# Conditioning of a hybrid decoder step: from split fp32r products to unsplit fp32 on four column tiles

**Trace summary.** The page is one execution under the profiler, slowest core; times in us unless marked ns, Lnnn a source line. Parts: engine busy times, 40 slices in busy tenths (PEclk is TensorE's granted clock), DMA queues, the critical chain, the costliest instruction groups (busy, mean ns, idle before and its releaser), DMA issues.

```text
span 2098.3 us, 39047 instructions
## 1 busy us (share of the span) xinstructions
PE 2017.3 (96%) x15100; PEld 1930.8 (92%) x15100; DVE 801.4 (38%) x1860; ACT 1008.1 (48%) x1546; POOL 1341.5 (64%) x561
## 2 busy tenths in 40 slices
PE   7999989998999999999999989999999999999997
PEld 4599989997998988989899989999999999999996
DVE  7846535443535454354434042332112222122212
ACT  6844336644445445464543355554344443344432
POOL 0076646664665656566687757777777777777763
PEclk9999999999999999999999999999999999999998
DMA  9966334443675766657685434444454544444442
GB/s 381 362 233 205 131 102 146 142 168 126 212 250 180 240 212 205 237 186 246 223 241 185 155 125 163 169 162 168 164 167 165 165 166 164 168 163 169 162 163 78
DMA packets 128708, 390.80 MB, mean 186 GB/s; under 512 B 27522, under 2 KB 36162, under 8 KB 127938
## 3 DMA queue, kind: packets, MB, share of 16 engines
q1 hardware_dynamic: 107440, 370.11, 51.8%
q10 hardware_dynamic: 21138, 18.90, 2.9%
HBM read 380.00 MB, written 8.88 MB: 185 GB/s over the span
## 4 chain that ended last, share of the span: by engine, by line
PE 88%; DVE 4%; ACT 2%; DMA 2%; issue 1%; POOL 1%; DVEq 1%; ACTq 0%; SPq 0%; PEldq 0%; POOLq 0%
PE bank L2167 24%; PE bank L2168 24%; PE bank L2172 24%; PE bank L2126 3%; PE bank L2122 2%; PE bank L2518 1%; PE bank L2510 1%; PE bank L2521 1%; DMA raw_c<-in_stream 1%; PE bank L2614 1%; PE bank L2199 1%; ACT hi_a L722 1%; DMA raw_b<-in_stream 1%; PE bank L2593 1%; POOL rest_a L682 1%
## 5 line engine op out<-in xcount | busy, mean ns | idle before, releaser
L682 POOL TENSOR_TENSOR rest_a<-raw_a,hi_a 128x1024 fp32r<-128x1024 f32 x209 | 507.0, 2431 | 341.9 <-ACT hi_a L722 341.8
L2167 PE MATMUL bank<-h_hi,hi_a 128*128 128x288 f32 x1592 | 439.0, 302 | 9.0 <-ACT hi_a L722 8.2
L2168 PE MATMUL bank<-h_lo,hi_a 128*128 128x288 f32 x1592 | 432.1, 297 | 0.0
L722 ACT ACTIVATE hi_a<-raw_a 128x1024 fp32r<-128x1024 f32 x254 | 267.1, 1057 | 315.3 <-PE bank L2172 258.5
L2167 PEld LDWEIGHTS bank<-h_hi,hi_a 128*128 128x128 f32 x1592 | 302.4, 190 | 13.1 <-issue 9.8
L2168 PEld LDWEIGHTS bank<-h_lo,hi_a 128*128 128x128 f32 x1592 | 303.1, 190 | 0.4
L682 POOL TENSOR_TENSOR rest_a<-raw_a,hi_b 128x1024 fp32r<-128x1024 f32 x92 | 222.6, 2420 | 124.8 <-ACT hi_b L722 124.8
L2172 PE MATMUL bank<-h_hi,rest_a 128*128 128x288 f32 x1656 | 253.6, 295 | 0.3
L2172 PEld LDWEIGHTS bank<-h_hi,rest_a 128*128 128x128 f32 x1656 | 231.7, 189 | 1.5 <-POOL rest_a L682 1.5
L682 POOL TENSOR_TENSOR rest_b<-raw_b,hi_a 128x1024 fp32r<-128x1024 f32 x74 | 179.2, 2422 | 78.1 <-ACT hi_a L722 78.1
L2167 PE MATMUL bank<-h_hi,hi_b 128*128 128x288 f32 x776 | 212.8, 300 | 1.8 <-DVE pd L1793 1.8
(11 more groups left out here) (499 smaller groups left out, 4365.9 us busy)
## 6 DMA issues: line engine op xcount, KB each, us to landing
raw_a<-in_stream SPq DMA_DIRECT2D x423, 512.0 KB, 3.4
raw_b<-in_stream SPq DMA_DIRECT2D x167, 512.0 KB, 3.3
raw_c<-in_stream SPq DMA_DIRECT2D x94, 512.0 KB, 3.3
st<-in_state ACTq DMA_DIRECT2D x16, 512.0 KB, 5.6
out_state_s<-st ACTq DMA_DIRECT2D x8, 512.0 KB, 5.6
x<-in_x SPq DMA_DIRECT2D x2, 1152.0 KB, 10.7
x<-in_x ACTq DMA_DIRECT2D x2, 1152.0 KB, 6.7
kt_c<-in_ck SPq DMA_DIRECT2D x16, 128.0 KB, 3.2
```

The lines of the kernel that those rows point to most:

```text
L682: nc.gpsimd.tensor_tensor(rest[r], raw[r], w_hi[q].bitcast(f32), ALU.subtract).then_inc(lo_ready, 1)
L722: A_(w_hi[q], raw[r], ACT.Copy).then_inc(hi_ready, 1)
L2167: MM(banks[c][:, 0:N], w_, hi_of(k), start=(first and k == 0), stop=False)
L2168: ins = MM(banks[c][:, 0:N], w_, lo_of(k), start=False, stop=False)
```

**Timings so far.**

| | before |
|---|---|
| time, median of 3 runs (lowest to highest) | 2102.48 us (2096.34 to 2104.65) |
| profiled execution, its time / its span | 2100.14 us / 2098.3 us |
| mean granted TensorE clock | 0.983 |
| busy: PE / DVE / ACT / POOL | 2017.3 (96%) / 801.4 (38%) / 1008.1 (48%) / 1341.5 us (64%) |
| chain that ended last: PE / DVE / ACT / DMA | 88% / 4% / 2% / 2% |
| DMA queue 1: packets, MB, share of 16 engines | 107440, 370.11 MB, 51.8% |
| DMA queue 10: packets, MB, share of 16 engines | 21138, 18.90 MB, 2.9% |

**Reference program.**

```python
ada = jnp.dot(jax.nn.silu(c), p["w_ada"]) + p["b_ada"]        # 9 rows (1 prompt, 8 samples) x 2048 @ 2048 x 12288
sh1, sc1, gt1, sh2, sc2, gt2 = jnp.split(ada[:, None, :], 6, axis=-1)
h = _rmsnorm(x, p["g_norm1"]) * (1.0 + sc1) + sh1
# h @ w_in, then branch A (gated delta rule) and branch B (sparse attention)
mix = (jax.nn.sigmoid(gate_gdn) * jnp.dot(o_gdn, p["w_gdn_out"])
       + jax.nn.sigmoid(gate_dsa) * jnp.dot(o_dsa, p["w_dsa_out"]))
x = x + gt1 * jnp.dot(mix, p["w_o"])
h2 = _rmsnorm(x, p["g_norm2"]) * (1.0 + sc2) + sh2            # then the ConvFFN, x += gt2 * ffn
```

**Modification.** Every conditioning slot is multiplied unsplit, in fp32, from the raw buffer. The four matmuls of a slot write four column tiles of one bank (output partitions 0, 32, 64, 96). In the first stage the four tiles take the four contraction tiles of a slot, and the product that turns the result (`turn`) adds the four up. In the mixed stage a slot holds one contraction tile of four neighbouring column groups: the load gathers it from four slots of the stream in runs of 1 KB (`load_four`), 16 such slots finish four groups at once, and there are 8 copies instead of 32. VectorE makes no rests any more, GpSimd those of the dense slots alone. In the mixed stage the raw ring has 6 buffers instead of 5 and the ring of hi parts 2 instead of 3; ScalarE makes the hi part of the next dense slot, where it was two slots of either kind ahead. `FILL` begins with a dense slot, and the conditioning slots weigh half as much when the fills are laid into the positions. A `drain` of VectorE is added in step 20 of the delta rule.

```diff
-RAW, RAW_I, RAW_M, RAW_A = 8, 6, 5, 4
-RING, RING_I, RING_A = 4, 3, 2
+RAW, RAW_I, RAW_M, RAW_A = 8, 6, 6, 4
+RING, RING_I, RING_M, RING_A = 4, 3, 2, 2
...
-WHOLE = [4 * n + 1 for n in range(4, 16)]
...
-FILL = "AADAADAADAADD" * (ND // 5)
+FILL = "DAADAADAADAAD" * (ND // 5)
...
-ON_DVE = [k == "A" and i % 2 == 1 for k, i in KIND]
-LO_BEFORE = [sum(1 for e in ON_DVE[:j] if e == ON_DVE[j]) for j in range(NFILL)]
-NDVE = sum(ON_DVE)
-A_LAST = [j for j, (k, i) in enumerate(KIND) if k == "A" and i % 4 == 3]
 TB = 4
-TURN_AT = {a + 1: g // TB for g, a in enumerate(A_LAST) if g % TB == TB - 1}
-LOOK = 2
+D_AT = [j for j, (k, _) in enumerate(KIND) if k == "D"]
+A_LAST = [j for j, (k, i) in enumerate(KIND) if k == "A" and i % KT == KT - 1]
+TURN_AT = {a + 1: g for g, a in enumerate(A_LAST)}
...
-    w = {"A": 8 * CT * P, "D": 24 * N}
+    w = {"A": 4 * CT * P, "D": 24 * N}
...
+            def load_four(r, use, at, k):
+
+                sp.wait_ge(raw_free[r], use + 1)
+                sp.dma_start(raw_m[r], A["stream"][ds(at, TB, step=KT // KS), :, k * CT * P:(k + 1) * CT * P].rearrange("s p n -> p s n")).then_inc(raw_in[r], 16)
...
-            for j in range(NFILL):
-                if not ON_DVE[j]:
-                    lo("mix", j)
+            for j in D_AT:
+                lo("mix", j)
...
                 for j in GAPS[p]:
-                    if j + LOOK < NFILL:
-                        hi("mix", j + LOOK)
+                    if KIND[j][0] == "D" and KIND[j][1] + 1 < ND:
+                        hi("mix", D_AT[KIND[j][1] + 1])
...
-                CP(cond_t[q:q + 2 * NCP, :], bank[2][0:2 * NCP, 0:CT * P]).then_inc(cond_cp, 1)
+                if g:
+                    dve.wait_ge(cond_done, 2 * KT // CT + g)
+                CP(cond_t[:, :], bank[2][:, 0:CT * P]).then_inc(cond_cp, 1)
...
                 if k == 20:
                     dve.wait_ge(G["pe"], g_pe(u, "s2"))
+                    dve.drain()
...
-            def cond_slot(name, out, j, s_, i=0, per=0):
-
-                r, _ = raw_at(name, j, i, per)
-                q, n = split_at(name, j, i, per)
-                pe.wait_ge(hi_ready, n + 1)
-                for k in range(KS):
-                    MM(out[0:2 * NCP, 0:CT * P], cact[:, s_ * KS + k, :, :].rearrange("p m n -> p (m n)"), w_hi[q][:, k, :],
-                       start=(s_ == 0 and k == 0), stop=False)
-                wait_rest(name, j, i, per)
-                for k in range(KS):
-                    last = MM(out[0:NCP, 0:CT * P], cact[:, s_ * KS + k, 0, :], rest[r][:, k, :],
-                              start=False, stop=(s_ * KS + k == KT - 1))
-                    if k == 0:
-                        last.then_inc(ring_free, 1)
-                last.then_inc(raw_free[r], 1)
-
-            def whole_slot(n, s_):
+            def cond(n, s_):
 
                 r, use = raw_at("ada1", 4 * n + s_)
+                if s_ == 0:
+                    pe.wait_ge(cond_cp, n + 1)
                 pe.wait_ge(raw_in[r], use * 16 + 16)
                 for k in range(KS):
-                    last = MM(bank[2 * (n % 2)][0:NCP, 0:CT * P], c_f[:, s_ * KS + k, :], raw[r][:, k, :],
-                              start=False, stop=(s_ * KS + k == KT - 1))
+                    last = MM(bank[2 * (n % 2)][32 * k:32 * k + NCP, 0:CT * P], c_f[:, s_ * KS + k, :], raw[r][:, k, :],
+                              start=(s_ == 0), stop=(s_ == KT // KS - 1))
                 last.then_inc(raw_free[r], 1)
 
-            def cond(n, s_):
-
-                if s_ == 0:
-                    pe.wait_ge(cond_cp, n + 1)
-                cond_slot("ada1", bank[2 * (n % 2)], 4 * n + s_, s_)
-
-            def turn(m):
-
+            def cond_four(j, g, k):
+
+                r, use = raw_at("mix", j)
+                if k == 0:
+                    pe.wait_ge(cond_cp, 2 * KT // CT + g + 3)
+                pe.wait_ge(raw_in[r], use * 16 + 16)
+                for q in range(TB):
+                    last = MM(bank[2][32 * q:32 * q + NCP, 0:CT * P], c_f[:, k, :], raw_m[r][:, q, :], start=(k == 0), stop=(k == KT - 1))
+                last.then_inc(raw_free[r], 1)
...
```

More of the change, by code:

```diff
@@ L81 @@
 ADA_GROUP = [n // 2 + (n % 2) * (KT // CT) for n in range(2 * KT // CT)]
-WHOLE = [4 * n + 1 for n in range(4, 16)]
-SPLIT_BEFORE = [j - sum(1 for w in WHOLE if w < j) for j in range(2 * KT // CT * (KT // KS) + 1)]
-NSPLIT = SPLIT_BEFORE[-1]
 SQUARE_AT, RMS_AT, XR_AT, PAIR_AT = 3, 7, 8, 9
@@ L155, in mix_slot @@
     if kind == "A":
-        return BASE["ada2"] + i
+        return BASE["ada2"] + TB * (KT // KS) * (i // KT) + i % KT // KS
     n, s = D_SLOTS[i]
@@ L239, in constants @@
     c["tsel"] = (np.arange(P)[:, None] % NS == np.arange(NS)[None, :]).astype(f)
-    c["folds"] = np.zeros((P, TB, NCP), f)
+    c["folds"], c["fold1"] = np.zeros((P, TB, NCP), f), np.zeros((P, NCP), f)
     for g in range(TB):
-        c["folds"][32 * g:32 * g + 2 * NCP, g] = np.concatenate([np.eye(NCP)] * 2)
+        c["folds"][32 * g:32 * g + NCP, g] = c["fold1"][32 * g:32 * g + NCP] = np.eye(NCP)
     c["eps"] = np.full((P, 1), EPS, f)
@@ L245, in constants @@
     return c
-CONST_SIZE = {"ident": P, "ones": P, "folds": TB * NCP, "eps": 1, "one": 1, "neg": P, "lev": LV * P, "neg_s": P, "lev_s": 2 * P, "pnm": NS, "maskb": DB * NS,
+CONST_SIZE = {"ident": P, "ones": P, "folds": TB * NCP, "fold1": NCP, "eps": 1, "one": 1, "neg": P, "lev": LV * P, "neg_s": P, "lev_s": 2 * P, "pnm": NS, "maskb": DB * NS,
               "bcol": DB, "rope": 4 * N, "rotm": 2 * P, "causal": 2 * SEQ, "causal_s": L_S,
               "sel": H, "tsel": NS}
-CONST_1 = 2 * P + TB * NCP + 2
+CONST_1 = 2 * P + (TB + 1) * NCP + 2
 DEAD = ("rope", "rotm", "causal", "causal_s")
@@ L293, in decoder_step @@
         ada = fixed.take("ada", [P, 6 * KT, NC])
-        cact = fixed.take("cact", [P, KT, 2, NCP], f32r)
+        c_f = fixed.take("c_f", [P, KT, NCP])
         ptab = fixed.take("ptab", [1, DB * (PAST // PAGE)], i32)
         heads_v = fixed.take("heads_v", [H, 2])
-        cond_t = Place(fixed.at).take("cond_t", [P, CT * P])
-        rsb = fixed.take("rsb", [P, N])
+        cond_t = fixed.take("cond_t", [P, CT * P])
         h_hi = fixed.take("h_hi", [P, KT, N], f32r)
@@ L316, in decoder_step @@
         rest_at = fixed.at
+        raw_m = raw[0:5] + [Place(ring_at).take("raw_m", [P, KS, CT * P])[:, :, :]]
+        rest_m = rest[0:5] + [Place(ring_at).take("rest_m", [P, KS, CT * P], f32r)[:, :, :]]
         pl = Place(rest_at)
@@ L324, in decoder_step @@
         sq1 = Place(qkv_at).take("sq1", [P, KT, N])
+        cond_u = Place(qkv_at + 4 * KT * N).take("cond_u", [P, CT * P])
+        cond_2 = (cond_t, cond_u)
         qkv = pl.take("qkv", [P, QKV_T, N])
@@ L392, in decoder_step @@
         amul = np_.take("amul", [P, KT, NC])
-        c_f = np_.take("c_f", [P, KT, NCP])
         gp = Place(ring_at + 2 * 4 * KS * CT * P)
@@ L477, in decoder_step @@
         hi_ready = sem("hi_ready")
-        lo_ready, lo_dve = sem("lo_ready"), sem("lo_dve")
+        lo_ready = sem("lo_ready")
         ring_free = sem("ring_free")
@@ L555, in split_at, with freed, raw_of, rest_in @@
         def split_at(name, j, i=0, per=0):
-            if name == "ada1":
-                return SPLIT_BEFORE[j] % RING, SPLIT_BEFORE[j]
+            if name == "in":
+                return j % RING_I, j
+            if name == "mix":
+                return (KIND[j][1] + 1) % RING_M, 4 * N_IN + KIND[j][1]
             s_ = BASE[name] + j
[L560 to L565, removed]
+            return (s_ + RING - 1) % RING, s_ - BASE["in"] - NA + i * per
+        assert BASE["go"] % RING == 0 and 4 * N_IN % RING_I == 1 and ND % RING_M == 0
+        def freed(name, j):
+            if name == "in":
+                return 1 + RING - RING_I
+            if name == "mix":
+                return 1 + RING - RING_M if KIND[j][1] else RING - RING_M
+            return 3 if (name, j) == ("go", 1) else 1
+        def raw_of(name, r):
+            return raw_m[r] if name == "mix" else raw[r]
+        def rest_in(name, r):
+            return rest_m[r] if name == "mix" else rest[r]
         def wait_fill(eng, j):
@@ L588, in load, with load_one @@
                              A["stream"][ds(slot, 1), :, :].rearrange("s p n -> (s p) n")).then_inc(raw_in[r], 16)
-            def load_one(r, use, at):
+            def load_one(r, use, at, ring=raw):
                 sp.wait_ge(raw_free[r], use + 1)
-                sp.dma_start(raw[r].rearrange("p k c -> p (k c)"), A["stream"][at, :, :]).then_inc(raw_in[r], 16)
+                sp.dma_start(ring[r].rearrange("p k c -> p (k c)"), A["stream"][at, :, :]).then_inc(raw_in[r], 16)
+            def load_four(r, use, at, k):
+                sp.wait_ge(raw_free[r], use + 1)
+                sp.dma_start(raw_m[r], A["stream"][ds(at, TB, step=KT // KS), :, k * CT * P:(k + 1) * CT * P].rearrange("s p n -> p s n")).then_inc(raw_in[r], 16)
             def page_of(k):
@@ L639, in _ @@
```

(124 more changed lines are left out.)

**Estimate beforehand.** TensorE was taken to bound the kernel almost everywhere, DMA the first 104 us. From 2102 us, 45 (cheaper slots), 12 (waits) and 4 (first stage) came off: 2041, rounded up to 2045 us for gaps; range 2022 to 2092.

**Outcome.** Change in run time: -2.8%.

The changed kernel takes 2044.08 us (median of 4 runs, 2039.29 to 2045.23) against 2103.16 us (4 runs, 2096.34 to 2104.65); the ratio is 0.9721, 95% interval 0.9706 to 0.9735. The profiled execution took 2045.23 us, its span is 2043.4 us. The profiled execution of the kernel before, 2100.14 us, lay 3 us under its median, so the two spans differ by 54.9 us and the medians by 59.1.

A forecast was written before the change was run, and what follows sets the result against it.

The forecast's parts named there:

- no overlap: Mixed stage, column tiles do not overlap at all: 128 slots cost 0.88 us more each, 113 us; time about 2200 us.
- an overlap of two: Mixed stage, only two column tiles overlap: a slot costs 0.92 us, only the waits are gained; time about 2085 us.
- TensorE is the bound of the mixed stage: Mixed stage, about 560 to 1110 us: TensorE bounds it; over the whole kernel it is busy 96% of the span.
- A slot falls from 0.95 to 0.6 us, 45 us in all: Mixed stage: overlapping column tiles make each of 128 conditioning slots 0.35 us cheaper, 45 us off the path.
- The allowance for imperfect overlap: Mixed-stage slot: 0.6 us assumed instead of 0.46 at full overlap, since issue and weight loads do not overlap perfectly.
- Waits for splits of about 12 us go: Mixed stage: conditioning waits on DVE and ACT, 8.0 + 4.3 + 1.5 us and some small ones, go; 12 us counted.
- Nothing else on TensorE grows; 4 us are kept for gaps: No growth of other products counted; 2041 rounded up to 2045 us for gaps the recurrence's chains leave open.
- Loads in runs of 1 KB do not bind: Conditioning loads in 1 KB runs should not bind, as queue 10 moved 894-byte packets at about 310 GB/s.
- GpSimd keeps up with all dense rests of the mixed stage: Mixed stage: GpSimd does all 80 dense rests, 192 us in a stage of 550, loses 64 others, should keep up.
- The first stage gives back about 4 us: First 104 us: DMA busy 97% at 372 GB/s, so lighter conditioning returns only about 4 us of TensorE's lag.

**Why the prediction was right in the sum, and wrong in three of its steps.**

The main cause of the gain is that four unsplit fp32 products on four column tiles run at the same time. From slot to slot they take 0.44 us back to back; the same products take 0.87 us on two tiles and 1.73 us on one, and one product alone takes as long as four. With one tile the kernel took 2181.88 us (one run), 77 us more than the kernel before, with two 2074.88, with four 2044.08. Over the 128 conditioning slots of the mixed stage TensorE spent 126 us before and 65 us after, by the time from each slot's start to the next instruction.

About half of the gain is there with two tiles, where a slot costs 0.93 us on average against 0.99 in the split form: the kernel is 30 us faster than the one before, 18 us of it in the mixed stage. There it comes mostly from TensorE's idle time, 31.8 us before and 11.2 with two tiles; splits, order of the fills and buffers changed together there, so what the splits alone are worth is not shown. The tiles of the first stage were not varied.

The Trainium skill, "TensorEngine Tiling (Array Packing)", section "Theoretical Speedup", gives up to four times for a dimension of at most 32. The trace agrees: 1.73 / 0.44 = 3.9 times, with ten stationary columns.

The prediction was 2045 us, a range of 2022 to 2092; the time is 2044.08 us. For no overlap it named about 2200 us, and for an overlap of two about 2085; with one tile and with two the kernel took 2181.88 and 2074.88 us. Point by point:

- **TensorE is the bound of the mixed stage.** Right while its products are long: from two tiles to one they grew by 111 us and the time by 107 us. From four tiles to two they grew by 54 us and the time by 30.8 us only: at 0.51 us a slot, other things show between them. The stage lies at 495.9 to 1062.4 us in the trace before, earlier than the 560 to 1110 us that the prediction gave.
- **A slot falls from 0.95 to 0.6 us, 45 us in all.** The mechanism was right and the term too small. A slot cost 0.99 us on average before; after, it cost 0.51 us with the change to other work and 0.44 us without, and the products lost 126.4 - 64.9 = 61.5 us. The allowance for imperfect overlap was not needed.
- **Waits for splits of about 12 us go.** They went, and others came. TensorE's idle time in the mixed stage is 31.8 us before and 28.5 us after. With the conditioning weights loaded in whole rows of 4 KB it is 17.1 us, 14.7 us less than before, so the term was about right but for the loads.
- **Nothing else on TensorE grows; 4 us are kept for gaps.** This step failed. TensorE's other products in the mixed stage, the dense ones and those of the delta rule, took 425 us instead of 408, by the time from one start to the next without idle time. Some 13 of these 16 us lie in the records next to a conditioning group, the last before it and the first behind it, 0.22 us each after and 0.12 before, in all 31 us and 18. With all products on one tile these records take 31 us too, so the four tiles are not the cause; which other part of the change is, no run shows.
- **Loads in runs of 1 KB do not bind.** This step failed. It rested on another queue, whose packets of 894 bytes moved at 310 GB/s of its own packet time; the queue of the weights moved 338 GB/s of its packet time in the mixed stage before and 291 with the runs (109.11 MB in 72.3% of 517.9 us). The conditioning weights in rows of 4 KB instead of runs of 1 KB made the kernel 14 us faster (2029.75 us). With the runs the state loads take 7.8 us to land instead of 4.8, and the DMA engines are busy for 409 us of the stage instead of 352. The Trainium skill, "DMA: Bandwidth & Descriptors", section "Specifications", puts the smallest transfer for line rate at 512 bytes. The measurement differs for this load: at 1 KB the DMA engines needed 57 us more for the same bytes, and the measurement decides.
- **GpSimd keeps up with all dense rests of the mixed stage.** Right: it was busy 188.3 us of 517.9, where the prediction said 192 us, and none of TensorE's listed waits there is for it.
- **The first stage gives back about 4 us.** It gave 8.9 us at its end. The prediction took the DMA share of 0.97 as the stage's limit, and this step failed: before the change, the chain that ended last has no load from 53.6 to 104 us but goes through VectorE with the rests of the splits, ScalarE and TensorE. Without splits the buffers came free earlier, the loads came at 409 GB/s instead of 369 from 20 to 94 us, and now they are the chain from 16 to 94.5 us. Some 2 us were lost again: TensorE waited for loads 17.3 us of these 74, the granted clock was 0.79 of full speed from 20 to 94 us (0.95 before) and 0.50 from 95.7 to 99.7 us, and the first dense products ran 0.24 us apart instead of 0.13, which is the lower clock of 1.2 GHz against 2.4.

The sum of what was measured: 61.5 us of conditioning products and 3.3 us of idle time, less 16.2 us added to other products, are the 48.6 us of the mixed stage; with 6.7 us ahead of it and 0.4 us lost behind, 54.9 us between the spans. The forecast was 57 us, and that it came so close is luck in part. The conditioning products gave 16 us more than assumed, and the first stage 3 us more. Against that, waits gave some 9 us less, for the loads in short runs, and other products took 16 us that the prediction had put at nothing, beside the 4 us for gaps.

**What to carry to other kernels.**

Where few columns are stationary, put independent products on the four column tiles: unsplit fp32 then costs a quarter (0.44 us for 1.73), here less than half of a split into two fp32r parts, and the work of splitting goes from the other engines too. Look at the load that the new layout needs before counting the gain: a gather that cuts rows of 4 KB to 1 KB lost 14 of about 73 us here, 8.5 us of it in waits behind loads that it did not touch (state and dense weights), so lay the weights out in the order in which the tiles want them. Price the waits that a change removes by what would come next: with two tiles two thirds of the idle time were gone, with four the next waits had taken their place.

**What the runs showed of the hardware.**

- Four fp32 products of ten stationary and 256 moving columns on four column tiles take as long as one (0.44 us each way); each has two records, and four records begin within 0.1 us.
- Loads of 512 KB in runs of 1 KB out of four slots slowed the loads beside them: a state load landed after 7.8 us instead of 4.8 (medians).
- A DMA share of 0.97 was not a full pipe: in the same stage the rate rose from 369 to 409 GB/s when the splits were gone that had held the buffers.
- A group of unsplit fp32 products is followed by other work about 0.1 us later than by the next such group, on one column tile (1.83 against 1.73 us) as on four (0.54 against 0.44 us).
